# A token mixer with no arithmetic on GpSimd, sums by accumulating transfers, and a ring of PSUM banks

**Profile.** How to read it: one execution, slowest core, us unless ns; L and a number is a source line. 1 busy time by engine, 2 the same in 40 slices (tenths; PEclk the granted TensorE clock), 3 DMA queues, 4 the chain that set the end, 5 groups by cost and what they waited for, 6 DMA issues and landing times.

```text
span 1004.3 us, 16231 instructions; the slowest of 8 cores (987.2 to 1004.3 us)
## 1 busy us (share of the span) xinstructions
PE 850.9 (85%) x4978; PEld 472.0 (47%) x4978; DVE 630.4 (63%) x1076; ACT 513.5 (51%) x950; POOL 360.0 (36%) x364
## 2 busy tenths in 40 slices
PE   0468667768876874989999989999999999999996
PEld 0243233333333331455666555444777777774442
DVE  2457787897898586568777776111788888881111
ACT  1265753873674565566556665211666666661111
POOL 4113222542442352253444444121444444442122
PEclk9859779988988896878889999999999999999998
DMA  9960100120030014234589992823333333310111
GB/s 192 194 171 1 45 8 1 64 85 22 25 116 7 22 40 97 53 96 86 94 146 182 204 185 54 192 102 109 95 66 66 67 64 65 64 23 22 63 42 70
DMA packets 33332, 82.85 MB, mean 82 GB/s; under 512 B 13856, under 2 KB 14304, under 8 KB 32352
## 3 DMA queue, kind: packets, MB, share of 16 engines
...
q1 hardware_dynamic: 21488, 43.74, 13.1%
...
## 4 chain that ended last, share of the span: by engine, by line
PE 64%; DVE 14%; issue 8%; ACT 6%; DMA 5%; POOL 1%; DVEq 0%; SPq 0%; ACTq 0%; POOLq 0%
PE ps L876 32%; PE ps L910 18%; PE ps L580 7%; DMA sb_x<-x 2%; DMA sb_arena<-w_up 2%; PE ps L880 2%; DVE sb_arena L1342 2%; DVE sb_arena L1399 2%; PE ps L693 2%; DVE sb_arena L1378 2%; DVE sb_arena L1282 2%; PE ps L595 2%; DVE sb_arena L1361 1%; DVE sb_arena L1390 1%; DVE sb_sm L1300 1%
## 5 line engine op out<-in xcount | busy, mean ns | idle before, releaser
L876 PE MATMUL ps<-sb_hn2T,sb_arena 128*128 128x343 bf16 (+1 forms) x2304 | 371.7, 321 | 9.5 <-DVE sb_arena L1558 5.0
L1558 DVE SCALAR_TENSOR_TENSOR sb_arena<-ps,sb_cst,sb_arena 128x341 f32<-128x341 f32 (+2 forms) x576 | 306.4, 589 | 82.4 <-ACT sb_arena L1209 82.0
L876 PEld LDWEIGHTS ps<-sb_hn2T,sb_arena 128*128 128x128 bf16 x2304 | 229.1, 101 | 131.3 <-issue 13.9
L1209 ACT ACTIVATE sb_arena<-ps,sb_cst 128x341 f32<-128x341 f32 (+2 forms) x288 | 187.7, 654 | 142.2 <-PE ps L876 70.8
L532 POOL TENSOR_TENSOR sb_arena<-sb_arena 128x342 bf16<-128x342 f32 x144 | 132.9, 923 | 227.1 <-ACT sb_arena L1190 172.1
L910 PE MATMUL ps<-sb_r,sb_arena 128*128 128x512 bf16 x816 | 176.4, 379 | 0.0
L580 PE MATMUL ps<-sb_arena,sb_r 128*128 128x512 bf16 (+1 forms) x480 | 117.8, 400 | 34.3 <-ACT sb_arena L987 12.0
L910 PEld LDWEIGHTS ps<-sb_r,sb_arena 128*128 128x128 bf16 x816 | 79.8, 98 | 95.9
L1584 DVE SCALAR_TENSOR_TENSOR sb_bc<-ps,sb_smf,sb_bc 128x1024 f32<-128x1024 f32 x17 | 21.8, 1284 | 155.7 <-ACT sb_smf L1235 155.7
L580 PEld LDWEIGHTS ps<-sb_arena,sb_r 128*128 128x128 bf16 x480 | 47.1, 111 | 97.0 <-issue 68.5
L1230 ACT ACTIVATE sb_bc<-ps 128x1024 bf16<-128x1024 f32 x17 | 17.4, 1023 | 142.5 <-PE ps L910 142.5
...
## 6 DMA issues: line engine op xcount, KB each, us to landing
...
sb_r<-w_in POOLq DMA_DIRECT2D x4, 1024.0 KB, 25.1
...
```

Of the source, the lines that this page charges most:

```text
L876: m = pe.matmul(bk[:, 0:n + 2], lhsT=wup[j % 3][:, kt, hb * 128:(hb + 1) * 128], rhs=hn2T[:, kt, t0:t0 + n + 2], start=(kt == 0), stop=(kt ...
L1209: act.activation(out=acc[:, 0:nq], in_=B[BANK[u] + i][:, 0:nq], func=AF.Identity, scale=C("wcf", 1, cc * 3), bias=C("bcf", 1, cc)).then_in ...
L1558: dve.scalar_tensor_tensor(out=acc[:, 0:nq], in0=bk[:, tap:tap + nq], scalar=C("wcf", 1, cc * 3 + tap), in1=acc[:, 0:nq], op0=ALU.mult, op ...
```

**Timings so far.**

| | us |
|---|---|
| median of 3 runs | 994.88 (994.02 to 994.96) |
| profiled execution, span | 1004.3 (cores 987.2 to 1004.3) |
| busy: PE / DVE / ACT / POOL | 850.9 / 630.4 / 513.5 / 360.0 |

**Reference program.**

```python
def layer(x, h0, conv_prev, ffn_prev, reset_first, ...):
    hn = rmsnorm(x, g_pre1)
    z = hn @ w_in                                  # 1024 -> 2048
    gate_a, xa, u, v = z[..., :512], z[..., 512:1024], z[..., 1024:1536], z[..., 1536:]
    xa_c, new_conv = causal_dwconv(xa, conv_prev, w_conv_a, b_conv_a)      # width 4
    h, h_last = rg_lru(xa_c, h0, w_r, b_r, w_i, b_i, lam, reset_first)     # h = a*h + b, per position
    ya = rmsnorm(h * jax.nn.gelu(gate_a), g_out_a)
    vn = layernorm(v, g_v, b_v)
    yb = rmsnorm(spatial_gate(u, vn, w_s, b_s), g_out_b)                   # u * (w_s @ vn + b_s), chunks of 128
    mix = jnp.concatenate([ya, yb], axis=-1) @ w_o
    x = x + rmsnorm(mix, g_post1)
    hn2 = rmsnorm(x, g_pre2)
    upc, new_ffn = causal_dwconv(hn2 @ w_up, ffn_prev, w_conv_f, b_conv_f) # width 3, 1024 -> 6144
    f = (jax.nn.gelu(upc[..., :D_FF]) * upc[..., D_FF:]) @ w_down          # 3072 -> 1024
    x = x + rmsnorm(f, g_post2)
    return x, h_last, new_conv, new_ffn, vn
```

**Modification.**

- GpSimd does no arithmetic in the token mixer, but for the sample tile's v output. The casts `xcb` go to VectorE, the squares to ScalarE (`act_sqb`, `act_sqa`), in pairs of channel tiles. The gain and bias of v are folded into `dve_t`, which reads the spatial product from PSUM, multiplies by the gain and adds a term made once (`s2P`, `s2S`); the two-row matmuls of the bias go.
- The residual sums become accumulating transfers started by GpSimd: x from memory onto the normalised mix in SBUF (`pool_acc`), and the channel mixer's result onto y in memory (`pool_c`). The reloads of y go.
- x has three slots for input and three for the sums, in place of nine; the w_up buffers lie on the same memory as x's slots.
- ScalarE computes the last tap of the convolution with its bias from PSUM, and still copies xa. Products, casts and halo copies of two channel tiles are one instruction; the scans are not.
- v, xa, u, gate, spatial and recurrence products take the banks 4 to 7 in turn, in the order of `RING_SEQ`.
- All engines have new orders, written out step by step. The channel mixer's units are as before, except for their places among the mixer's last steps, the waits, and when w_down is loaded.

```diff
 LATE = 18
-WDN0 = 7
-LATE_J = 16
+NXI = 3
+NXO = 3
+RB = [4, 5, 6, 7]
+WDN = {20 + 4 * n: n for n in range(12)}
+HIN = {0: 2, 1: 5, 2: 6, 3: 7, 4: 8}
...
+NORM_SEQ = [
+    (1, 0), (1, 1), (1, 2), (1, 3), (1, 4), (1, 5), (2, 0), (1, 6), (1, 7), (1, 8), (1, 9), (2, 1), (1, 10), (2, 2),
...
+RING_SEQ = [
+    ("c", 0, 0), ("c", 0, 1), ("c", 0, 2), ("c", 0, 3), ("v", 0, 0), ("s", 0, 0), ("x", 0, 0), ("x", 0, 1),
+    ("x", 0, 2), ("s", 0, 1), ("r", 0, 0), ("i", 0, 0), ("r", 0, 1), ("i", 0, 1), ("u", 0, 0), ("x", 0, 3),
+    ("s", 0, 2), ("u", 0, 1), ("s", 0, 3), ("u", 0, 2), ("u", 0, 3), ("g", 0, 0), ("g", 0, 1), ("x", 1, 0),
+    ("g", 0, 2), ("x", 1, 1), ("r", 0, 2), ("i", 0, 2), ("g", 0, 3), ("r", 0, 3), ("i", 0, 3), ("v", 1, 0),
...
-    hnT = [ca.take([128, 8, 512], BF16) for _ in range(2)][::-1]
+    hnT = [ca.take([128, 8, 512], BF16) for _ in range(2)]
     vnb = [ca.take([128, 512], BF16) for _ in range(4)]
-    vS = [ca.take([128, 512], F32) for _ in range(2)]
-    xa1 = ca.take([128, 515], F32)
-    xc = [ca.take([128, 512], F32) for _ in range(2)]
-    xcb = [ca.take([128, 512], BF16) for _ in range(2)]
+    tb = [ca.take([128, 512], F32) for _ in range(2)]
+    xa4 = ca.take([128, 4, 516], F32)
+    xc = ca.take([128, 4, 512], F32)
+    xcb = ca.take([128, 2, 512], BF16)
     ii = ca.take([128, 2, 512], F32)
     aa = ca.take([128, 2, 512], F32)
+    rr = ca.take([128, 2, 512], F32)
+    sq = ca.take([128, 4, 512], BF16)
     ya = ca.take([128, 4, 512], F32)
     yb = ca.take([128, 4, 512], F32)
-    sq = [ca.take([128, 512], BF16) for _ in range(2)]
-    rr = ca.take([128, 2, 512], F32)
+    rg = ca.take([128, 2, 512], F32)
+    yT0 = ca.off
     yT = ca.take([128, 8, 512], BF16)
-    mixn = ca.take([128, D], F32)
     xnb = [ca.take([128, D], BF16) for _ in range(2)]
-    stg = ca.take([128, 8, 128], BF16)
-
+
+    cs_ = Carve(yT0)
...
+    xi = [xio[:, n, :] for n in range(NXI)]
+    xo = [xio[:, NXI + n, :] for n in range(NXO)]
+    stg = hn2T[:, :, 2 + NPH:2 + NPH + 128]
+
+    wup = [xio[:, n, :].bitcast(BF16).rearrange("p (a b) -> p a b", a=8) for n in range(3)]
     cb = Carve()
...
     def sp_load(t):
-        if t >= 9:
-
-            sp.wait_ge(m_xs[t % 9], 16)
-            sp.wait_ge(v_xn, NORM[(2, t - 9)] + 1)
-        sp.dma_start(out=x1[:, t % 9, :], in_=x_d[ROW[t], :, :]).then_inc(m_x[t % 9], 16)
+        if t >= NXI:
+
+            sp.wait_ge(v_xn, NORM[(1, t - NXI)] + 1)
+        sp.dma_start(out=xi[t % NXI], in_=x_d[ROW[t], :, :]).then_inc(m_x[t % NXI], 16)
 
     def sp_store(t):
 
-        sp.wait_ge(l_x1, t + 1)
-        sp.dma_start(out=y_d[ROW[t], :, :], in_=x1[:, t % 9, :]).then_inc(m_xs[t % 9], 16)
+        sp.wait_ge(m_ac[t % NXO], 16 * (t // NXO + 1))
+        sp.dma_start(out=y_d[ROW[t], :, :], in_=xo[t % NXO]).then_inc(m_xs[t % NXO], 16)
+
+    def sp_h2(t):
         if t not in TILES[0]:
             sp.wait_ge(v_hn2, t + 1)
             sp.dma_start(out=h2_d[:, :, hcol(t) - 2:hcol(t) + 126], in_=stg[:, :, :]).then_inc(m_h2, 16)
-
-    def sp_reload(t):
-
-        sl = CSLOT[t]
-        if t == 0:
-            sp.wait_ge(m_y[sl], 16)
-        else:
-            sp.wait_ge(m_xs[sl], 32 if sl < 8 else 16)
-            if t > 9:
-                sp.wait_ge(m_y[sl], 16)
-        sp.dma_start(out=x1[:, sl, :], in_=y_d[ROW[t], :, :]).then_inc(m_x[sl], 16)
-
-    def sp_out(t):
-        sp.wait_ge(l_x, CI[t] + 1)
-        sp.dma_start(out=y_d[ROW[t], :, :], in_=x1[:, CSLOT[t], :]).then_inc(m_y[CSLOT[t]], 16)
...
-    def pool_xcb(k, ct):
-        q, N = 4 * k + ct, width_of(k)
-        pool.wait_ge(v_cv, 4 * (q + 1))
-        if q >= 2:
-            pool.wait_ge(p_ri, 2 * (q - 1))
-        pool.tensor_copy(out=xcb[ct % 2][:, 0:N], in_=xc[ct % 2][:, 0:N]).then_inc(l_xcb, 1)
-
-    def pool_sqb(k, hd):
-
-        q, N = 4 * k + hd, width_of(k)
-        pool.wait_ge(v_yb, q + 1)
-        if q >= 2:
-            pool.wait_ge(p_ssa, q - 1)
-        pool.tensor_tensor(out=sq[hd % 2][:, 0:N], in0=yb[:, hd, 0:N], in1=yb[:, hd, 0:N], op=ALU.mult).then_inc(l_sqb, 1)
-
-    def pool_sqa(k, ct):
-        q, N = 4 * k + ct, width_of(k)
-        pool.wait_ge(v_ya, q + 1)
-        pool.wait_ge(p_ssb, q + 1)
-        pool.tensor_tensor(out=sq[ct % 2][:, 0:N], in0=ya[:, ct, 0:N], in1=ya[:, ct, 0:N], op=ALU.mult).then_inc(l_sqa, 1)
...
-    def pool_x1(k, s):
+        pool.tensor_tensor(out=vo, in0=vo, in1=bvb[:, :], op=ALU.add).then_inc(l_vs, 1)
+
+    def pool_acc(k, s):
+
         t = tiles_of(k)[s]
         pool.wait_ge(v_mn, t + 1)
-        xs = x1[:, t % 9, :]
-        pool.tensor_tensor(out=xs, in0=mixn[:, :], in1=xs, op=ALU.add).then_inc(l_x1, 1)
...
     def pool_c(h):
         for t in TILES[h]:
-            xs = x1[:, CSLOT[t], :]
-            sl = CSLOT[t]
-            pool.wait_ge(m_x[sl], (48 if sl < 8 else 32) if h == 0 else 48 if sl in (0, 8) else 64)
-            pool.wait_ge(v_t2, CI[t] + 1)
-            pool.tensor_tensor(out=xs, in0=t2[CI[t] % 2][:, :], in1=xs, op=ALU.add).then_inc(l_x, 1)
+            ci = CI[t]
+            pool.wait_ge(v_t2, ci + 1)
+            if ci == 0:
+                pool.wait_ge(m_xs[0], 16 * 6)
+                pool.wait_ge(m_xs[1], 16 * 6)
+                pool.wait_ge(m_xs[2], 16 * 5)
+            pool.dma_start(out=y_d[ROW[t], :, :], in_=t2[ci % 2][:, :], accum_op=ALU.add).then_inc(m_ya[ci % 2], 16)
+
+    def pool_a():
+        pool_vs()
+        pool_acc(0, 0)
+        pool_acc(1, 0)
+        pool_acc(1, 1)
+        pool_acc(1, 2)
+        pool_acc(1, 3)
+        pool_acc(2, 0)
...
+    def pe_ring(kind, k, i):
+
+        n = RING[(kind, k, i)]
+        if n >= 4:
+            was, k0, i0 = RUSER[n - 4]
+            q0 = 4 * k0 + i0
+            if was == "c":
+                pe.wait_ge(v_cs, i0 + 1)
+            elif was == "v":
+                pe.wait_ge(a_vn, tiles_of(k0)[i0] + 1)
+            elif was == "s":
+                pe.wait_ge(v_t, q0 + 1)
+            elif was == "r":
+                pe.wait_ge(a_th, 2 * q0 + 1)
+            elif was == "i":
+                pe.wait_ge(a_th, 2 * q0 + 2)
+            elif was == "x":
+                pe.wait_ge(a_tp, q0 + 1)
+            elif was == "u":
+                pe.wait_ge(v_yb, q0 + 1)
+            else:
+                pe.wait_ge(a_gg, q0 + 1)
+        return B[RB[n % 4]]
...
+    def pe_s(k, hd):
+        tiles = tiles_of(k)
+        ws = wsS if k == 0 else wsP
+        if k == 0 and hd == 0:
+            pe.wait_ge(m_ws, 16 * 8)
+        out = pe_ring("s", k, hd)
+        for s in range(len(tiles)):
             if k == 0:
-                pe.wait_ge(m_win[1], 16)
-
-        if ct % 2 == 1:
-            pe.wait_ge(a_xa, q)
-        elif q > 0:
-            pe.wait_ge(a_gg, q)
-        pe_proj(B[6], k, 512 + ct * 128, p_xa)
-
-    def pe_u(k, hd):
-        q = 4 * k + hd
-        if q == 0:
-            pe.wait_ge(m_win[2], 16)
-        if hd % 2 == 1:
-            pe.wait_ge(v_yb, q)
-        else:
-            pe.wait_ge(a_xa, q + 2)
-        pe_proj(B[6], k, 1024 + hd * 128, p_u)
-
-    def pe_g(k, ct):
-        q = 4 * k + ct
-        if q == 0:
-            pe.wait_ge(m_win[3], 16)
-        if ct % 2 == 1:
-            pe.wait_ge(a_gg, q)
-        else:
-            pe.wait_ge(v_yb, q + 2)
-        pe_proj(B[6], k, ct * 128, p_g)
-
-    def pe_s(k, hd):
-        q, N = 4 * k + hd, width_of(k)
-        tiles = tiles_of(k)
-        bank = B[4 + hd % 2]
-        ws, rhs2 = (wsS, rhs2S) if k == 0 else (wsP, rhs2P)
-        if k == 0 and hd == 0:
-            pe_cs()
-            pe.wait_ge(v_cs, 2)
-
-        if hd < 2:
-            pe.wait_ge(a_vn, tiles[-1] + 1)
-        else:
-            pe.wait_ge(a_th, 8 * k + 4)
-        n = len(tiles)
-        for s in range(n):
-            pe.matmul(bank[:, s * 128:(s + 1) * 128], lhsT=lhs2[0:2, hd * 128:(hd + 1) * 128],
-                      rhs=rhs2[0:2, hd * 128:(hd + 1) * 128], start=True, stop=False)
-            if hd == 0:
-                pe.wait_ge(l_gv, tiles[s] + 1)
-            m = pe.matmul(bank[:, s * 128:(s + 1) * 128], lhsT=vnb[s][:, hd * 128:(hd + 1) * 128], rhs=ws[:, hd, :],
-                          start=False, stop=True)
+                pe.wait_ge(l_vb, 1)
+            elif hd == 0:
+                pe.wait_ge(a_vn, tiles[s] + 1)
+            m = pe.matmul(out[:, s * 128:(s + 1) * 128], lhsT=vnb[s][:, hd * 128:(hd + 1) * 128], rhs=ws[:, hd, :],
+                          start=True, stop=True)
         m.then_inc(p_s, 1)
 
     def pe_ri(k, ct):
         q, N = 4 * k + ct, width_of(k)
         if q == 0:
             pe.wait_ge(m_wri, 16 * 4)
-        pe.wait_ge(l_xcb, q + 1)
-
-        if ct % 2 == 0:
-            pe.wait_ge(a_s, q + 2)
+        pe.wait_ge(v_xb, 2 * k + ct // 2 + 1)
+        for kind, wt in (("r", wr_bd), ("i", wi_bd)):
+            out = pe_ring(kind, k, ct)
+            pe.matmul(out[:, 0:N], lhsT=wt[:, ct, :], rhs=xcb[:, ct % 2, 0:N], start=True, stop=True).then_inc(p_ri, 1)
+
+    def pe_ss(k, g):
```

(207 more changed lines are left out.)

1502 lines of the change are left out of this document (898 added, 604 removed), and 16 rows, old and new, of tables (NORM_SEQ, RING_SEQ).

**Outcome.** The edit saved 4.8% of the run time.

| | us |
|---|---|
| before, median of 4 runs | 994.80 (994.02 to 994.96) |
| changed, median of 4 runs | 947.96 (its undisturbed runs 945.0 to 948.57) |
| ratio | 0.952, 95% interval 0.9504 to 0.9536 |
| profiled execution after, span | 946.3 (cores 934.1 to 946.3) |

The kernel became 47 us faster. In some executions the cores of one die run at a lower clock, before and after alike; the profiled execution before is one of them (1004.3 us), so places in time are compared on core 4 of the other die, and ratios by undisturbed runs alone.

What follows compares the result with a forecast made beforehand. The token mixer, about the first 420 us, was taken to bound the gain: no engine full, waits chained through VectorE steps and short projections. 995 - 60 (steady stretch) - 15 (start and end) = 920 us, range 882 to 958.

Steps and rivals of the forecast that it cites:

- GpSimd as a brake on VectorE: Token mixer's steady part: GpSimd's 109 us of arithmetic slows VectorE; y scaling averages 938 ns, 683 in a pure run of four.
- VectorE saves 35 us of 300 and gains 20: Steady mixer stretch: shorter VectorE steps save some 35 us of 300; paired casts and one spatial product per head add 20.
- 0.26 us off each scaling of y: VectorE in the steady mixer stretch: each of 32 scalings of y gets 0.26 us shorter.
- A tap lost 0.12 us, not 0.19: VectorE in the steady mixer stretch: about 0.19 us off each of 42 convolution taps.
- the gated input 0.64, not 0.5: VectorE in the steady mixer stretch: about 0.5 us off each of 16 gated inputs.
- not about 200: Steady mixer stretch: VectorE, ScalarE and TensorE all then hold about 200 us of work.
- TensorE loses 13 us of bias matmuls: Steady mixer stretch: the 56 two-row bias matmuls go, 13.1 us of TensorE.
- the stretch fills to 85%, 300 becomes 240: Steady mixer: four-bank ring, three residual slots and no 2.7 us GpSimd add let it fill to about 85%, 300 to 240.
- a danger above 10 us: Residual sums: accumulating transfers over 10 us each make output tiles wait 17 times, about 1005 us; slower 0.10.
- start and end give 15 us: Start and end of the token mixer give an estimated 15 us more.

**Why the prediction was right, and where its sizes were off.**

The forecast was 920 us in a range of 882 to 958; the kernel took 948 against 995 before. The direction was right, and so was the reading of GpSimd as a brake on VectorE; the gain was 47 us and not 75. Two sizes were wrong in opposite directions and partly cancelled, and the range was 76 us wide, so that 948 lies inside it is in part luck.

**The main cause of the gain is that the mixer is no longer held by VectorE's steps, which GpSimd's arithmetic lengthened.** With GpSimd's steps cut to 16 columns and nothing else changed, the old kernel took 955.2 us in place of 993.1. With an unread load put behind each of those short steps it took 994.7 us again (ratio 0.9994). VectorE was busy 630.4 us in the old kernel, 582.8 in the narrowed one and 624.0 with the load behind. Its gated input shows the brake directly: 1246 ns per 512 columns before, 686 in the narrowed kernel, 970 with the load put behind. A part of the 39 us can be steps that queued behind GpSimd's load; the runs don't split it off.

**In the new order the same brake costs little, so the gain does not belong to GpSimd's removal alone.** With an unread load put back on GpSimd in the first blocks of the changed kernel, about as dense there as the old work (GpSimd busy 72 us of 200, before 74), the gated input took 1889 ns in place of 1220 and VectorE was busy 20.5 us longer, yet the kernel took 951.1 us, 5 more: 44 of the 47 us were still there. With a load to the end it took 964.1, but there TensorE stood 10 us for w_up that the loaded queue issued late. That load lengthened VectorE's work only half as much as the old order's did: there 41 us more of its busy time cost 39 us, here 20.5 cost 5. So either part of the change, the unloading of GpSimd or the new order with its banks, kept most of the gain without the other, and no run divides the 47 us between them.

**The new order also pays for the moved work.** The narrowed old kernel (955) left the casts, squares and sums out, the changed one (948) does them on other engines or as transfers. It depends on its banks and on lighter TensorE work: with the two-row bias matmuls put back, 961 to 968 us; with one bank of the ring fewer in flight, 979 in the one run there is. These numbers do not add up to the gain, since each is taken from a different kernel.

**Step "VectorE saves 35 us of 300 and gains 20": the first right, the second not.** The narrowed kernel's 47.6 us less, over a mixer of about 420, are an estimated 34 us per 300. The terms were uneven: the forecast took 0.26 us off each scaling of y by setting its mean duration, 938 ns, against 683 ns, which is the length of a run of four divided by four; such steps overlap a little, and each of the four took 741 ns by itself. In the changed kernel the mean was 747, so 0.19 us came off. A tap lost 0.12 us, not 0.19, and the gated input 0.64, not 0.5. The casts (0.69 us a pair) and the spatial products (0.74 us each) did come, but the first tap (7.6 us in the stretch before) and most of the halo copies (8.9 us) left VectorE, which the forecast did not count: its busy time went from 630.4 to 576.0 us. The forecast's own sum had a slip here: 236 less 35 plus 20 is 221, not about 200, and 221 us at 85% fill 260 us, which makes 940 us and not 920.

**Step "TensorE loses 13 us of bias matmuls": a little undersized.** In the stretch, the two-row and the spatial matmuls together held TensorE 20.1 us before; the spatial ones alone hold it 4.5 after. Over the whole kernel it is 24.7 and 6.9, and with two-row matmuls put back it is 23.9 and the kernel 14 to 20 us slower.

**Step "the stretch fills to 85%, 300 becomes 240": this failed.** VectorE came to 68% (205 of 300 us), ScalarE to 69%, TensorE to 73%. From the first to the last output projection of the mixer the time fell from 343.1 to 316.5 us on one core, 27 us where 60 were forecast. The prediction named the accumulating transfer only as a danger above 10 us, and priced it at zero below. It takes 5.7 us where the add took 2.7, with the store and the next load of x behind it on the same issuing engine. Without the residual sum the kernel took 928.5 us, 17 less. With the loads of x issued ahead of the stores it took 936.7, 9 less. The two must not be added: leaving the sum out also frees those loads (ScalarE's wait for x fell from 19.6 us to 1.6). So 17 of the missing 28 us are found, and the rest stays open.

**Step "start and end give 15 us": nothing at the start, more at the end.** The first output projection came at 83.6 us, before at 82.9, so the start gave nothing. At the end the up-projection overlaps the mixer for 55 us in place of 22. Of the 52.7 us by which the channel mixer's results come earlier on that core, this leaves an estimated 26 (52.7 less 26.6) to the end, where part of 15 was forecast.
